# A two-layer diffusion trunk step: ScalarE issues layer 0's modulation-row transfers, and the first mixer's weight slices rotate through seven slots instead of three

### What is the reference?

```
for l in (0, 1):
    mc = (silu(c_ctx) @ w_mod[l] + b_mod[l]).reshape(1, 1, 6, 1024)   # rows for the context group
    ms = (silu(c)     @ w_mod[l] + b_mod[l]).reshape(1, 1, 6, 1024)   # rows for the latent group
    hc = rms_norm(xc, norm_mix_g[l]) * (1 + mc[1]) + mc[0]
    hs = rms_norm(xs, norm_mix_g[l]) * (1 + ms[1]) + ms[0]
    oc, os = mixer(hc, w_in, w_out), mixer(hs, w_in, w_out)
    #   layer 0: gated depthwise convolution (31 taps) beside grouped-query attention
    #   layer 1: Fourier mixing beside a short gated convolution
    xc, xs = xc + mc[2] * oc, xs + ms[2] * os
    hc = rms_norm(xc, norm_ffn_g[l]) * (1 + mc[4]) + mc[3]            # hs likewise
    # expert retrieval: 8 heads, the best 16 of 16384 experts per token and head
    #   act = gelu(u_tab[eidx] . h);  y = sum(softmax(score) * act * v_tab[eidx])
    xc, xs = xc + mc[5] * peer(hc), xs + ms[5] * peer(hs)
y = rms_norm(x, final_norm_g)
```

### What was edited?

ScalarE, instead of SyncE, issues the stores of layer 0's modulation rows and the loads that bring the context group's rows back; it waits for each round trip in its own program, at two places between its activations. SyncE's program for the context mixer is then the weight slices one behind the other, apart from the store of k and v. It waits for the second store of rows before the loads of the expert query weights. The first 35 slices (24 of `w_mod`, 7 of `w_in`, 4 of `w_out`) go through seven slots, the three of before and four that lie in the v ring's space, so a slice waits for the one seven places ahead of it. From the first slice of `peer_wq` on there are three slots as before. The latent group's rows and all of layer 1's are still issued by SyncE.

```diff
--- before.py
+++ after.py
@@ -35,6 +35,7 @@
 NU = 8
 NV = 8
 NW = 3
+NX = NV // 2
 WC = 256
 QUARTER = P // 4
 V_LAG = 8
@@ -183,12 +184,13 @@
     mod(1, 1)
     mix(1, CTX)
     mix(1, SMP)
-    plan, counts = {}, [0] * NW
-    for n, (key, last, dmas) in enumerate(order):
-        slot = n % NW
-        counts[slot] += 16 * dmas
-        before = order[n - NW] if n >= NW else None
-        plan[key] = (slot, counts[slot], before)
+    head = [key for key, _, _ in order].index(("wq", 0, CTX, 0, 0))
+    plan, counts, users = {}, [0] * (NW + NX), [None] * (NW + NX)
+    for n, entry in enumerate(order):
+        slot = n % (NW + NX) if n < head else (n - head) % NW
+        counts[slot] += 16 * entry[2]
+        plan[entry[0]] = (slot, counts[slot], users[slot])
+        users[slot] = entry
     return plan
 
 
@@ -295,7 +297,7 @@
         act_chain = sem("act_chain")
         box_ready = [sem(f"box_ready{i}") for i in range(BOXES)]
         box_free = [sem(f"box_free{i}") for i in range(BOXES)]
-        w_landed = [sem(f"w_landed{i}") for i in range(NW)]
+        w_landed = [sem(f"w_landed{i}") for i in range(NW + NX)]
 
         named = {}
 
@@ -418,10 +420,17 @@
             box, use = boxes[key]
             eng.wait_ge(box_free[box], use + 1)
 
+        def slot_view(slot):
+            if slot < NW:
+                home = w_slots[:, slot, 0:DC * WC]
+            else:
+                home = v_ring[:, 2 * (slot - NW):2 * (slot - NW) + 2, :].rearrange("p a d -> p (a d)")
+            return home.rearrange("p (c n) -> p c n", c=DC)
+
         def weight(pe, key):
             slot, count, _ = weights[key]
             pe.wait_ge(w_landed[slot], count)
-            return w_slots[:, slot, 0:DC * WC].rearrange("p (c n) -> p c n", c=DC)
+            return slot_view(slot)
 
         def weight_keys(key):
             return w_slots[:, weights[key][0], DC * WC:DC * WC + 2 * P].rearrange("p (j d) -> p j d", j=2)
@@ -434,8 +443,7 @@
             elif before is not None:
                 box, use = boxes[before[1]]
                 sp.wait_ge(box_ready[box], use + 1)
-            view = w_slots[:, slot, 0:DC * WC].rearrange("p (c n) -> p c n", c=DC)
-            sp.dma_start(view, src.rearrange("(c p) n -> p c n", p=P)[:, :, col:col + WC]).then_inc(w_landed[slot], 16)
+            sp.dma_start(slot_view(slot), src.rearrange("(c p) n -> p c n", p=P)[:, :, col:col + WC]).then_inc(w_landed[slot], 16)
             if extra is not None:
                 sp.dma_start(weight_keys(key), extra).then_inc(w_landed[slot], 16)
 
@@ -568,6 +576,18 @@
         def is_scale(s):
             return s // 4 in (1, 4)
 
+        def mod_out(eng, l, part):
+            lo, hi = MOD_SLICES[part]
+            eng.wait_ge(S("mod_taken", l), hi)
+            eng.wait_ge(S("mod_row", l), 4 * (part + 1))
+            for j in range(2):
+                eng.dma_start(modrow[l, :, lo // 4:hi // 4].rearrange("g m (k j n) -> j g (m k) n", j=2, n=P)[j],
+                              mod_at(l, part, "row")[32 * j:32 * j + 2, :].rearrange("g (k n) -> g k n", n=P)
+                              ).then_inc(S("mod_out", l), 16)
+
+        def bc_rows(eng, l, g, m, slot, name):
+            eng.dma_start(BC[:, slot, :], modrow[l, g, m].partition_broadcast(P)).then_inc(S(name, l, g), 16)
+
         block = ctx.enter_context(nc.Block())
 
 
@@ -601,19 +621,8 @@
                     if s == NW - 1:
                         beside()
 
-            def mod_out(l, part, beside=lambda: None):
-                lo, hi = MOD_SLICES[part]
-                sp.wait_ge(S("mod_taken", l), hi)
-                sp.wait_ge(S("mod_row", l), 4 * (part + 1))
-                for j in range(2):
-                    sp.dma_start(modrow[l, :, lo // 4:hi // 4].rearrange("g m (k j n) -> j g (m k) n", j=2, n=P)[j],
-                                 mod_at(l, part, "row")[32 * j:32 * j + 2, :].rearrange("g (k n) -> g k n", n=P)
-                                 ).then_inc(S("mod_out", l), 16)
-                beside()
-                sp.wait_ge(S("mod_out", l), 32 * (part + 1))
-
             def load_bc(l, g, m, slot, name):
-                sp.dma_start(BC[:, slot, :], modrow[l, g, m].partition_broadcast(P)).then_inc(S(name, l, g), 16)
+                bc_rows(sp, l, g, m, slot, name)
 
             def mix_in(l, g):
 
@@ -672,7 +681,7 @@
 
             def out_in(l, g, q):
                 lo, hi = PARTS[g][q]
-                if q == 0:
+                if q == 0 and (l, g) != (0, CTX):
                     sp.wait_ge(S("h_tok", l, g), len(BLOCKS[g]))
                     load_bc(l, g, 2, 2, "bc_gate")
                     load_bc(l, g, 4, 0, "bc_ffn")
@@ -741,14 +750,11 @@
             mod_in(0)
             mod(0, 0, lambda: mod_rows_in(0, (0, 1)))
             x_in(0, CTX)
-            even_in(CTX, 0, 2)
-            mod_out(0, 0, lambda: even_in(CTX, 2, 3))
-            bc_in(0, CTX)
-            even_in(CTX, 3)
+            even_in(CTX)
             mod(0, 1)
             kv_out()
-            mod_out(0, 1)
             out_in(0, CTX, 0)
+            sp.wait_ge(S("mod_out", 0), 64)
             prep(0, CTX, 0)
 
             mix_in(0, SMP)
@@ -770,7 +776,8 @@
             for part in range(2):
                 mod(1, part)
             for part in range(2):
-                mod_out(1, part)
+                mod_out(sp, 1, part)
+                sp.wait_ge(S("mod_out", 1), 32 * (part + 1))
             load_h(3)
 
             segment(3, 0, SMP, 0)
@@ -1321,7 +1328,7 @@
                 act.wait_ge(S("xm_in", l, g), 16 * len(BLOCKS[g]))
                 give(nc.scalar.activation(dst, box[:, 0:4 * rows].rearrange("p (c r) -> p c r", c=4), ACT.Copy), ("cwT", l, g))
 
-            def norm(l, g, name, q=None):
+            def norm(l, g, name, q=None, beside=lambda: None):
 
                 lo, hi = (0, len(BLOCKS[g])) if q is None else PARTS[g][q]
                 at = 0 if name == "hT" else 12
@@ -1341,6 +1348,7 @@
                     if b > lo:
                         h_sb(l, g, name, b - 1, q)
                         rows(n)
+                beside()
                 h_sb(l, g, name, hi - 1, q)
                 rows(n)
 
@@ -1404,12 +1412,13 @@
                 give(nc.scalar.activation(cat(b)[:, 4:8, :], box[:, 0:512].rearrange("p (c t) -> p c t", c=4), ACT.Copy),
                      ("oT", g, b))
 
-            def conv_norm(g, q):
+            def conv_norm(g, q, beside=lambda: None):
                 lo, hi = PARTS[g][q]
                 t = P * (hi - lo)
                 out = conv_out(g)[:, :, lo * P:hi * P]
                 given(act, ("mean", g, q))
                 nc.scalar.activation(conv_sq(g, q), out, ACT.Square).then_inc(S("conv_sq", g), 1)
+                beside()
                 rows(rate(0, g, "conv_norm", q) // 2)
                 box = take(act, ("var", g, q))
                 give(nc.scalar.activation(small(1)[:, 0:t], box[:, 0:t], ACT.Sqrt, bias=eps[:, 0:1]), ("var", g, q))
@@ -1499,13 +1508,29 @@
                 scores(l, g, 0, 3, 4)
                 stored(act, l, g, 0, 3)
 
+            def first_rows():
+
+                act.wait_ge(S("mod_out", 0), 32)
+                bc_rows(act, 0, CTX, 1, 0, "bc_in")
+                bc_rows(act, 0, CTX, 0, 1, "bc_in")
+
+            def other_rows():
+
+                act.wait_ge(S("mod_out", 0), 64)
+                act.wait_ge(S("h_tok", 0, CTX), 1)
+                bc_rows(act, 0, CTX, 2, 2, "bc_gate")
+                bc_rows(act, 0, CTX, 4, 0, "bc_ffn")
+                bc_rows(act, 0, CTX, 3, 1, "bc_ffn")
+
             cond(0)
+            mod_out(act, 0, 0)
             cw_sb(0, CTX)
-            norm(0, CTX, "hT")
+            norm(0, CTX, "hT", beside=first_rows)
             even_a(CTX)
             even_qkv(CTX)
             attend(CTX, 0)
-            conv_norm(CTX, 0)
+            mod_out(act, 0, 1)
+            conv_norm(CTX, 0, other_rows)
             norm(0, CTX, "h2T", 0)
             enter(0, 0, CTX)
             take_h(0)
```

### What does the profiler show before the change?

How to read it: one execution, slowest core, us unless ns; L and a number is a source line. 1 busy time by engine, 2 the same in 40 slices (tenths; PEclk the granted TensorE clock), 3 DMA queues, 4 the chain that set the end, 5 groups by cost and what they waited for, 6 DMA issues and landing times.

```text
span 4537.0 us, 39717 instructions
## 1 busy us (share of the span) xinstructions
PE 2242.7 (49%) x11298; PEld 1073.8 (24%) x11298; DVE 2700.9 (60%) x6959; ACT 1065.7 (23%) x3546; POOL 2433.9 (54%) x2564
## 2 busy tenths in 40 slices
PE   4668566667633433333563287634773333333333
PEld 3544243335302200000441033512430000000000
DVE  1555848774474576677256553365657676677673
ACT  0122223322221122222122121221232222222221
POOL 0033435543474477677247633375457776777675
PEclk8878686678865766656776688766886555565555
DMA  5777788878799999999899977899999999999998
GB/s 180 246 280 271 242 315 315 310 275 298 265 409 375 385 390 409 409 409 408 297 356 408 409 262 275 305 385 357 368 371 409 409 409 400 404 405 400 405 404 302
DMA packets 576969, 1580.07 MB, mean 348 GB/s; under 512 B 49898, under 2 KB 237258, under 8 KB 576626
## 3 DMA queue, kind: packets, MB, share of 16 engines
q0 software_dynamic: 368640, 1342.34, 76.6%
q1 hardware_dynamic: 185650, 214.79, 14.1%
q10 hardware_dynamic: 22464, 20.46, 1.3%
HBM read 1551.21 MB, written 26.18 MB: 348 GB/s over the span
## 4 chain that ended last, share of the span: by engine, by line
DMA 33%; PE 25%; POOL 12%; DVE 12%; issue 11%; ACT 4%; SPq 2%; POOLq 0%; ACTq 0%; DVEq 0%
DMA v_ring<-in_peer_v_dram,idx_v 13%; PE ps_box L942 10%; POOL v_ring L826 8%; DMA u_ring<-in_peer_u_dram,idx 7%; PE ps_v L887 6%; POOL u_ring L816 5%; DMA w_slots<-in_w_mod_dram 4%; DVE u_ring L1610 4%; PE ps_box L1100 3%; DMA w_slots<-in_peer_keys_dram 3%; DMA w_slots<-in_w_in_odd_dram 2%; DMA w_slots<-in_w_out_odd_dram 1%; DVE HT L1828 1%; PE ps_box L1002 1%; PE ps_box L1019 1%
## 5 line engine op out<-in xcount | busy, mean ns | idle before, releaser
L1610 DVE CUSTOM_DVE_ANT_0 u_ring<-u_ring,h_cur 128x1024 f32<-128x1024 f32 x1280 | 1534.1, 1216 | 652.8 <-DMA u_ring<-in_peer_u_dram,idx 635.2
L816 POOL DMA_INDIRECT u_ring<-in_peer_u_dram,idx x1280 | 1216.7, 951 | 1175.5 <-DVE act_v L1610 627.0
L887 PE MATMUL ps_v<-v_ring,w_diag 128*32 128x512 f32 x5120 | 1030.4, 946 | 1516.6 <-DMA v_ring<-in_peer_v_dram,idx_v 1398.4
L826 POOL DMA_INDIRECT v_ring<-in_peer_v_dram,idx_v x1280 | 1217.1, 951 | 909.1 <-PE ps_v L887 539.4
L887 PEld LDWEIGHTS ps_v<-v_ring,w_diag 128*32 128x32 f32 x5120 | 198.8, 149 | 2261.8 <-issue 1659.4
L942 PE MATMUL ps_box<-HT,w_slots 128*128 128x128 f32 (+2 forms) x1792 | 490.6, 438 | 88.8 <-DMA w_slots<-in_w_in_odd_dram 36.9
L1241 ACT ACTIVATE w_v<-w_tok 32x4 f32<-32x4 f32 x1280 | 265.5, 207 | 821.5 <-DVE w_tok L1668 799.0
L942 PEld LDWEIGHTS ps_box<-HT,w_slots 128*128 128x128 f32 x1792 | 305.1, 217 | 282.7 <-issue 182.5
L1251 ACT ACTIVATE idx_v<-idx 32x4 uint32<-32x4 uint32 x1280 | 265.5, 207 | 248.7 <-PE ps_v L887 233.9
L1100 PE MATMUL ps_box<-w_slots,CAT 128*128 128x256 f32 x640 | 158.3, 411 | 64.4 <-DMA w_slots<-in_w_out_odd_dram 41.2
L1257 ACT ACT_TABLE_LOAD x79 | 101.4, 1283 | 363.3 <-DVE act_v L1610 345.2
(11 more groups left out here) (164 smaller groups left out, 2168.3 us busy)
## 6 DMA issues: line engine op xcount, KB each, us to landing
w_slots<-in_w_mod_dram SPq DMA_DIRECT2D x48, 1024.0 KB, 7.9
w_slots<-in_peer_wq_dram SPq DMA_DIRECT2D x48, 1024.0 KB, 10.2
u_ring<-in_peer_u_dram,idx POOLq DMA_INDIRECT x1280, 12.1
v_ring<-in_peer_v_dram,idx_v POOLq DMA_INDIRECT x1280, 12.1
w_slots<-in_w_in_odd_dram SPq DMA_DIRECT2D x16, 1024.0 KB, 17.0
w_slots<-in_w_in_even_dram SPq DMA_DIRECT2D x14, 1024.0 KB, 9.5
w_slots<-in_w_out_even_dram SPq DMA_DIRECT2D x12, 1024.0 KB, 15.6
w_slots<-in_w_out_odd_dram SPq DMA_DIRECT2D x12, 1024.0 KB, 19.6
```

The lines of the kernel that those rows point to most:

```text
L816: pool.indirect_dma_start(out=u_ring[:, k % NU, :], out_offset=None, in_=u_rows, in_offset=bass.IndirectOffsetOnAxis(ap=idx[:, h % 2, k:k ...
L826: pool.indirect_dma_start(out=v_ring[:, k % NV, :], out_offset=None, in_=v_rows, in_offset=bass.IndirectOffsetOnAxis(ap=idx_v[:, h % 2, k: ...
L887: last = nc.tensor.matmul(ps_v[QUARTER * q:QUARTER * q + QUARTER, 512 * half:512 * half + 512], w_diag[:, c % GROUPS, q, :], v_ring[:, (r ...
L1610: nc.vector.tensor_tensor_reduce(u_ring[:, k % NU, :], u_ring[:, k % NU, :], h_cur[:, :], 1.0, 0.0, ALU.mult, ALU.add, act_v[:, h % 2, k:k ...
```

### What were the times without the change?

| | us |
|---|---|
| median of 3 executions | 4539.96 |
| lowest, highest | 4531.38, 4540.07 |
| the profiled execution, its own time | 4538.85 |
| span of the profiled execution | 4537.0 |
| busy: TensorE matmul | 2242.7 (49%) |
| busy: VectorE | 2700.9 (60%) |
| busy: GpSimd | 2433.9 (54%) |
| busy: ScalarE | 1065.7 (23%) |
| DMA, mean rate over the span | 348 GB/s |

### What was predicted before the run?

It took the start, a chain of waits ahead of the first gather, as the bound, with savings moving the gather segments forward whole: 12 + 24 - 3 = 33 us, so 4540 becomes 4507 us, range 4490 to 4525.

### Faster or slower?

New time over old: 0.9964, so close to no change.

| | before | after |
|---|---|---|
| median, us | 4540.17 | 4520.19 |
| lowest, highest, us | 4531.38, 4546.06 | 4514.75, 4526.80 |
| executions | 6 | 6 |
| ratio, 95% interval | | 0.9964 (0.9953 to 0.9975) |
| span of the profiled execution, us | 4537.0 | 4516.8 |

The kernel is faster by about 16 us (4540.17 x 0.0036; the interval gives 11 to 21), half of the 33 us forecast. The two medians alone, and the two profiled executions, differ by 20 us, which the interval still holds. The time lies within the range given, near its upper end.

What follows compares the result with a forecast made beforehand.

Steps and rivals of the forecast that it cites:

- the two waits inside the projection: Input projection: with seven slots the second and third pair come in time, so chain waits of 5.5 and 5.5 us go.
- the 12 us for the modulation rows: Before the norm: ScalarE stores the rows when ready, round trip stays 15.6 us, norm starts near 50.6; 12 us saved.
- The strongest rival: Row transfers held behind the weight-slice backlog, some 10 us on each of four legs; ends about 4545; slower had 0.03.
- The wait of 6.8 us for a modulation slice in the attention: Attention: seven slots should remove this 6.8 us wait, though VectorE and the DMA engines are busy there.
- my sum: Late slices in projection, attention and output: 27.4 us of waits, of which 24 were kept.
- The output slices: Before the output matmuls: the 9.7 us wait for the first output slice should go with seven slots.
- ScalarE's standing still for the second round trip: Between two steps of the convolution's norm: ScalarE waits and issues three loads, an added cost of about 2 us.

### Why the forecast had the direction right and twice the gain

**The main cause of the measured gain** is that the weight slices are there when TensorE wants them. From the norm to the end of the input projection the kernel with the change takes 32.4 us (63.86 to 96.24) instead of 42.5 (63.26 to 105.72): 10.1 us. With the seven slots alone, and SyncE issuing the rows, the same stretch took 33.3 us; with ScalarE issuing them and three slots it took 43.2. So the slots do it. A further 5.1 us come between the attention and the first output matmul.

The step that priced the two waits inside the projection at 5.5 us each, 11.0 in all, held in its sum, but not as I had read it. TensorE stood idle for 5.5 us at the first wait and for only 2.1 us at the second, since it did 16 of its matmuls within that second stretch of the chain. The other 2.5 us are matmul time (31.0 us before, 28.4 after), most of it in the 64 matmuls behind the first wait. These are the windows of those matmuls, first before and then after (window, its length, busy us of TensorE's matmuls, TensorE's weight loads, VectorE, ScalarE and GpSimd, then granted clock, DMA share, GB/s):

```profile
84.10:93.00 8.90, 8.86 (x65) 8.89 (x66) 0.29 (x1) 0.28 (x1) 0.00 (x0) 0.82 0.28 87
```

```profile
78.60:85.90 7.30, 7.30 (x67) 7.29 (x66) 0.58 (x2) 0.56 (x3) 0.00 (x0) 1.00 0.85 276
```

Behind 5.5 us in which TensorE did almost nothing its granted clock was 0.82 (in part 1.2 GHz) and they took 8.9 us (0.80 and 9.1 us with three slots and ScalarE issuing the rows); without the wait it stayed at 1.00 (2.4 GHz) and they took 7.3. That this and the missing idle time together come near 11 us was luck. Nothing is given back in the gather segments: 13.5 us at the last output eviction, 14.4 at the first segment's end.

**The step that failed** is the 12 us for the modulation rows. I saw that the rows were ready at 35.0 us, that SyncE issued their store at 47.7, and blamed SyncE's place in its program. ScalarE did issue the store at 35.5, and it landed at 55.6 us instead of 58.0; the loads back then took 7.7 us instead of 4.8, beside weight slices at 346 to 360 GB/s, and the rows were there at 63.9 us instead of 63.3. What had held SyncE was ten loads of the query and key gains issued just before, 1,280 packets of 256 bytes, which moved at 16 to 23 GB/s with a DMA share of 0.07 to 0.08. They hold a store on another queue as well: with the weight slices held back it took 12.7 us (35.8 to 48.5), and none of its packets moved before 46 us. With only the ten gain loads moved behind the weights, the changed kernel got its rows back at 49.0 us and took 0.9932 (0.9918 to 0.9945) of the time before, about 31 us less. That this is nearly the 33 us forecast proves nothing about the sum, as the start gave 23.9 us of it (last output eviction at 177.81 us) and the rest came in the gather segments. And with only that move made in the kernel before, where SyncE still issues the rows and three slots are kept, the store went out at 35.5 us, the rows were back 15.2 us earlier and the last output eviction came 10.9 us earlier: the 12 us were there, but not behind SyncE's order.

The trace of before held the warning, in windows that the prediction did not use (the same columns):

```profile
34.00:40.00 6.00, 0.64 (x4) 0.50 (x4) 0.94 (x4) 2.90 (x5) 0.00 (x0) 0.67 0.07 20
40.00:46.00 6.00, 0.00 (x0) 0.00 (x0) 0.00 (x0) 0.00 (x0) 0.00 (x0) 0.50 0.07 18
```

SyncE's issue of a weight slice took 12.6 us there although its slot was free, and the DMA engines were at 7%. Weight slices in flight would have shown as a rate of 200 to 300 GB/s, as they do from 46 us on (223 and 302); here something slow and small was in the way.

The Trainium skill, page DMA: Bandwidth & Descriptors, section Issuing engines are not separate DMA queues, says that transfers started by different engines run on the same 16 DMA engines and that spreading them saves only the issuer's time. These traces agree: the issue moved by 12.2 us, the landing by 2.4 (58.0 to 55.6). The same page's section Queues, rings and completion order says that each DMA engine takes turns between queues packet by packet; by that alone a store on ScalarE's queue should slip past the gains. Here it did not, even with no weight slice in flight (12.7 us); the measurement decides. The store was held before any of its packets moved, so the engines had nothing of it to take a turn with; at what point it was held is not shown.

**The strongest rival** of my forecast, that the backlog of weight slices would hold the rows by 10 us on each of four legs and undo the gain, was partly right in effect and wrong in cause. With the weight slices held back but the gains left in place the store needed 12.7 us; with the weights there and the gains gone, 4.8 us; with both, 19.6 us. I had looked for the hold-up in the large transfers; it was in the small ones.

**The wait of 6.8 us for a modulation slice in the attention** was no gain either. The four waits of the chain add up to 27.5 us (27.4 in my sum); of them I kept 24, and so about half of this one; the stretch from the projection's end to the attention's end became 1.7 us longer (65.6 to 67.3 us). VectorE's own 45.2 us of work in 52.2 us was what the stretch was made of. In the list of waits of the kernel before, TensorE stands still for the modulation slices 1.8 us in those 52.2, so the 6.8 us in the chain were for the most part a transfer with work beside it:

```profile
PE ps_v L913 <- DMA w_slots<-in_w_mod_dram: 1.8, 2, 1.0
```

And TensorE's matmuls took 2.8 us more at a granted clock of 0.89 instead of 0.94. With the gain loads late in the kernel before, the stretch became 3.6 us longer (69.2 us) at a granted clock of 0.80 instead of 0.90, which is most of what was lost between the 15.2 us of the rows and the 10.9 us of the last output eviction. Why the clock was lower there was not tried.

**The output slices** were counted at 9.7 us, the whole of the transfer in the chain. The right price was the time until the matmuls' other input was ready: in the kernel before the activations were done at 178.5 us and the matmuls began at 185.5, so 7.0 us. ScalarE's standing still for the second round trip cost 1.9 us (7.2 to 9.1 us from the store's issue to the activations' end), as estimated. The difference is the measured 5.1.

The sum as measured: -0.6 for the rows, +10.1 for the projection, -1.7 for the attention, +5.1 ahead of the output matmuls and +0.6 in them is 13.5 us.

**Neither part alone** gives the whole. With only the seven slots the kernel took 0.9988 (0.9979 to 0.9997), with only ScalarE's issuing 0.9995 (0.9986 to 1.0004), together 0.9964 (0.9953 to 0.9975). With three slots the second store of rows followed the output slices and took 6.5 us; with seven it ran alone in 2.3 us.

### What carries over to other kernels?

Before a wait of an issuing engine is put down to its program order, look at the DMA rate of that stretch: here an issue of 12 us with engines at 7% meant that small packets were in the way, and moving the blocked transfer to another queue did not free it, while moving the small loads behind the urgent ones did. A wait for a transfer is worth only the time that the engine really stands still, up to when its next input arrives, not the transfer's length. Small round trips that another engine waits for should find the queues empty: the same store took 2.3 us behind weights that had landed and 6.5 us behind weights just issued.

### What did the runs show of the hardware that was not expected?

- Ten loads that spread 64 float32 over 128 partitions, 1,280 packets of 256 bytes and 0.33 MB in all, moved at 16 to 23 GB/s with a DMA share of 0.06 to 0.08, wherever they stood in the program. A single DMA engine that passes them in turn is not the whole of it: from 44 to 46 us in the run whose weight slices were held until the store had landed, 160 packets took 7.2% of sixteen engines' time, 2.3 us in a window of 2. Whether the making of their descriptors, the reading of the same bytes 128 times or something else sets the pace was not tried.
- A store of two times 8 KB on another queue waited for them: 12.7 us with nothing else in flight, 19.6 us with weight slices queued behind them, 4.8 us among weight slices alone, 2.3 us on idle queues. With three slots and ScalarE issuing, the issue itself was held: ScalarE's two store instructions took 9.1 us (from 35.2 us on), where they took 0.8 in the kernel after.
